# One decoder step on one core: inter-chunk products of gated linear attention for two heads per matmul, and a narrower causal mask

**Profiler page.** One profiled execution on the slowest core, in us unless ns is written; L12 is line 12 of the kernel. 1 busy time (PEld: TensorE's weight loads), 2 busy tenths in 40 slices (PEclk: granted clock), 3 DMA queues, 4 the chain that ended last, 5 costly groups with the idle time before them and its releaser, 6 DMA issues.

```text
span 2322.8 us, 43264 instructions
## 1 busy us (share of the span) xinstructions
PE 2247.9 (97%) x17964; PEld 2158.1 (93%) x17964; DVE 995.6 (43%) x1254; ACT 666.3 (29%) x1004; POOL 1135.9 (49%) x765
## 2 busy tenths in 40 slices
PE   7999999998999999999999999999999999999998
PEld 7989898987999999999998989888889999999997
DVE  3262744642454434312625357265234534442234
ACT  3222214342133222222423031233311422222234
POOL 4464545554744434444546545455456434434444
PEclk9999999999999999999999999999999999999999
DMA  5522316235242332233344241331443332222231
GB/s 140 143 56 71 79 46 131 74 91 148 83 130 84 89 90 82 75 88 100 83 118 101 55 103 46 66 124 43 142 123 114 98 91 84 87 86 76 86 97 57
DMA packets 371675, 213.76 MB, mean 92 GB/s; under 512 B 34338, under 2 KB 356998, under 8 KB 370770
## 3 DMA queue, kind: packets, MB, share of 16 engines
q1 hardware_dynamic: 369714, 205.11, 32.2%
q10 hardware_dynamic: 1824, 6.69, 0.8%
HBM read 195.88 MB, written 15.88 MB: 91 GB/s over the span
## 4 chain that ended last, share of the span: by engine, by line
PE 87%; DVE 5%; POOL 2%; ACT 2%; issue 2%; DMA 1%; SPq 0%; DVEq 0%; POOLq 0%; ACTq 0%
PE G L630 75%; PE M L1799 1%; POOL wL L576 1%; POOL wH L570 1%; PE M L1871 1%; PE M L1830 1%; PE M L717 1%; DMA d_V<-in_cache_v 1%; DVE MG L1955 1%; POOL sq L686 1%; PE M L1286 0%; PE M L737 0%; PE M L1595 0%; PE M L1269 0%; PE M L1318 0%
## 5 line engine op out<-in xcount | busy, mean ns | idle before, releaser
L630 PE MATMUL G<-xH,wH 128*128 128x272 f32 x3616 | 777.1, 296 | 22.7 <-DMA d_V<-in_cache_v 6.6
L630 PE MATMUL G<-xH,wL 128*128 128x272 f32 x3616 | 750.8, 289 | 0.0
L630 PE MATMUL G<-xL,wH 128*128 128x272 f32 x3616 | 749.3, 289 | 0.0
L622 POOL TENSOR_TENSOR wL<-raw,wH 128x1024 fp32r<-128x1024 f32 (+2 forms) x186 | 421.1, 2264 | 586.2 <-ACT wH L2051 290.4
L630 PEld LDWEIGHTS G<-xH,wH 128*128 128x128 f32 x3616 | 569.3, 189 | 55.9 <-issue 29.4
L630 PEld LDWEIGHTS G<-xL,wH 128*128 128x128 f32 x3616 | 571.6, 190 | 0.0
L630 PEld LDWEIGHTS G<-xH,wL 128*128 128x128 f32 x3616 | 568.2, 190 | 0.0
L570 POOL TENSOR_TENSOR wH<-raw,ones 128x512 fp32r<-128x512 f32 x240 | 267.1, 1133 | 482.2 <-PE G L630 476.9
L576 POOL TENSOR_TENSOR wL<-raw,wH 128x512 fp32r<-128x512 f32 x240 | 332.6, 1406 | 9.4
L550 ACT ACTIVATE wH<-raw 128x1024 fp32r<-128x1024 f32 (+2 forms) x116 | 105.7, 911 | 324.6 <-PE G L630 302.9
L2051 ACT ACTIVATE wH<-raw 128x1024 fp32r<-128x1024 f32 x82 | 87.0, 1061 | 325.8 <-PE G L630 325.8
(11 more groups left out here) (366 smaller groups left out, 2780.2 us busy)
## 6 DMA issues: line engine op xcount, KB each, us to landing
raw<-in_w_in SPq DMA_DIRECT2D x72, 512.0 KB, 3.9
raw<-in_w_gate SPq DMA_DIRECT2D x48, 512.0 KB, 4.0
raw<-in_w_ffn_gate SPq DMA_DIRECT2D x44, 512.0 KB, 3.8
raw<-in_w_ffn_up SPq DMA_DIRECT2D x44, 512.0 KB, 3.8
raw<-in_w_branch SPq DMA_DIRECT2D x24, 512.0 KB, 3.6
raw<-in_w_ffn_down SPq DMA_DIRECT2D x32, 384.0 KB, 3.4
raw<-in_w_ffn_down SPq DMA_DIRECT2D x32, 320.0 KB, 3.1
d_kr<-in_cache_k SPq DMA_DIRECT2D x32, 256.0 KB, 2.8
```

What stands on the lines that cost most here:

```text
L622: pool.tensor_tensor(wL[n % SPLIT][:, 0:kb(j), :], raw[n % RAW][:, 0:kb(j), :], wH[n % SPLIT][:, 0:kb(j), :].bitcast(F32), ALU.subtract).t ...
L630: mm = pe.matmul(G[:, slot, half, 0:HALF], w[n % SPLIT][:, wk, :], x[:, xk, half * HALF:(half + 1) * HALF], start=(start and at == 0 and w ...
```

**Old kernel.**

| what | value |
|---|---|
| time before, median of 3 runs (lowest to highest) | 2327.76 us (2323.2 to 2330.46) |
| profiled execution, its own time | 2324.61 us |
| profiled execution, span | 2322.8 us |
| granted TensorE clock, mean | 0.993 |
| TensorE busy | 2247.9 us (97%) |
| GpSimd busy | 1135.9 us (49%) |
| VectorE busy | 995.6 us (43%) |
| ScalarE busy | 666.3 us (29%) |

**Task.**

```python
# gated linear attention, per chunk of 64 tokens, 4 heads, key width 64, value width 128
A = jnp.where(mask, jnp.einsum('bhtd,bhsd->bhts', qg, kg), 0.0)
o = jnp.einsum('bhtd,bhdv->bhtv', qg, S) + jnp.einsum('bhts,bhsv->bhtv', A, vi)
S = jnp.exp(b_last)[..., 0, :, None] * S + jnp.einsum('bhsd,bhsv->bhdv', kd, vi)

# differential attention over the prompt, query blocks of 128 tokens, 2*4 heads of width 64
s = jnp.einsum('bqhd,bkhd->bhqk', qb, k).astype(jnp.float32) * scale
s = jnp.where(k_pos[None, :] <= qp[:, None], s, -jnp.inf)
a = jax.nn.softmax(s, axis=-1).reshape(B, H, 2, qb.shape[1], Lk)
w = a[:, :, 0] - lam * a[:, :, 1]
return jnp.einsum('bhqk,bkhv->bqhv', w, v32)
```

**Change tried.** In the linear attention the four products within the chunks now come first, one per head. Then each product with a state is made for a pair of heads at once: the moving operand and the destination have two blocks of 64 columns, 128 in all. Only the first head's matmul has `start=True`. In `scores` of the differential attention, the mask is written for the diagonal block alone in every query block; before, the first three query blocks wrote it over two blocks.

```diff
                     for hd in range(HEADS):
-                        pe.matmul(M[:, 1, hd * P:(hd + 1) * P], gv[:, i, hd, :], g_A[:, i % 2, hd, :], start=True, stop=False,
+                        pe.matmul(M[:, 1, hd * P:(hd + 1) * P], gv[:, i, hd, :], g_A[:, i % 2, hd, :], start=(hd == 0), stop=False,
                                   skip_group_check=True)
-                        for m in (n - 1, n):
-                            if m:
-                                t0 = m * CH
-                                mm = pe.matmul(M[:, 1, hd * P + t0 % P:hd * P + t0 % P + CH], g_S[:, m - 1, hd // 2, :],
-                                               g_qz[:, hd, t0:t0 + CH], start=False, stop=(m == n), skip_group_check=True)
+                    for m in (n - 1, n):
+                        for p in range(2 if m else 0):
+                            t0 = m * CH
+                            dst = M[:, 1, :].rearrange("p (h t) -> p h t", h=HEADS)[:, 2 * p:2 * p + 2, t0 % P:t0 % P + CH]
+                            mm = pe.matmul(dst, g_S[:, m - 1, p, :], g_qz[:, 2 * p:2 * p + 2, t0:t0 + CH],
+                                           start=False, stop=(m == n), skip_group_check=True)
                     mm.then_inc(s.g_o_ps, 1)
...
                     for m in range(2):
-                        if i < PT - 1:
-                            pe.matmul(M[:, m, i * P:(i + 2) * P].rearrange("p (o n) -> p o n", o=2), identR[:, :],
-                                      negR[:, :].unsqueeze(1).to_broadcast([P, 2, P]), start=True, stop=False,
-                                      skip_group_check=True)
-                        else:
-                            pe.matmul(M[:, m, i * P:(i + 1) * P], identR[:, :], negR[:, :], start=True, stop=False,
-                                      skip_group_check=True)
+                        pe.matmul(M[:, m, i * P:(i + 1) * P], identR[:, :], negR[:, :], start=True, stop=False,
+                                  skip_group_check=True)
```

**Estimate beforehand.** The prediction took TensorE to bound the kernel. Full tiles 5.2 us, first tiles 1.0 us and masks 1.7 us sum to 7.9 us; less about 0.7 us, this gave 2320.6 us, range 2315 to 2327.

**Outcome.** The kernel needs nearly the same time, 0.36% less.

| | before | after |
|---|---|---|
| median time | 2325.61 us (20 runs, 2319.94 to 2331.0) | 2316.11 us (20 runs, 2311.85 to 2320.14) |
| profiled execution, its own time | 2324.61 us | 2311.85 us |
| its span | 2322.8 us | 2310.0 us |
| its mean granted TensorE clock | 0.993 | 0.996 |

The ratio is 0.9964 with a 95% interval of 0.9956 to 0.9973: the kernel is 8.4 us faster by the ratio, between 6.3 and 10.2 us. By the medians it is 9.5 us.

A forecast was written before the change was run, and what follows sets the result against it.

The forecast's parts named there:

- The claim that TensorE bounds the kernel: Whole kernel: TensorE holds 87% of the chain that ended last, so its time saved in the mixers comes off the end.
- this term: Linear attention, full tiles: 2.62 us falls to 1.76 us, 0.86 us less, three tiles in two layers, 5.2 us.
- The first tile of a layer: Linear attention: it has half of the state products and saves about 0.5 us, twice, 1.0 us.
- The masks: Scores of the attention: two maps cost 0.17 us over one block against 0.24 us over two, 24 x 0.07 = 1.7 us.
- one step about them: Scores loop: where TensorE waits for VectorE, the mask is ahead of the maxima, so its saving of 0.07 us counts too.
- The 0.7 us taken off for the two separate blocks: Paired state products: a pass with separate blocks may run slower, or time turn into waits; about 0.7 us deducted.
- The strongest way to a slower kernel: Linear attention: strided blocks make 56 state records take 0.30 us, not 0.11 us, 10.6 us in all; over 0.3% slower 0.05.

**Why the prediction was right, and which terms were off.**

**The claim that TensorE bounds the kernel here holds.** The chain of waits goes through TensorE for 87% of the span before and 85% after. With each mask of the scores written four times in the kernel before, TensorE had 22.6 us more of records (an estimate from the starts), and the kernel became 19.7 us slower at an equal granted clock (23.5 us by the ratio of the runs). The rest, 2.8 us, went into four waits for VectorE.

**The main cause of the gain is that 56 of the 112 records of the products with the states are gone.** With two heads in one matmul a full tile of the linear attention takes 1.78 us in place of 2.62 us, and TensorE leaves the linear attention 3.08 us earlier in layer 0 and 3.07 us earlier in layer 1. With the pairs alone, the old masks put back, the kernel took 2315.62 us against 2325.71 us before and 2316.11 us with the whole change. With the new order alone, still one head per product, the same tile took 2.62 us as before and the time did not change (ratio 1.0001). So it is the count of records, not their order.

**The size of this term was right for a reason that was half right.** The forecast read 0.10 us for a record of 64 columns and 0.11 us for one of 128, and got 0.86 us for a full tile and 6.2 us in all; by the starts a full tile saves 0.85 to 0.90 us, and all tiles 6.15 us. The records of 64 columns in fact cost 0.108 to 0.112 us, the same as those of 128: the chain's split between the two kinds, which alternate, misled. The first tile of a layer was put at 0.5 us and gave 0.44 us.

**The masks were mis-sized, and one step about them failed in part.** The forecast had 24 x 0.07 = 1.7 us, and held that a mask counts even where TensorE waits for VectorE, since it stands ahead of the maxima in the same loop. With the masks alone changed, 20 of the 24 scores saved about 0.06 us each, 1.2 us in all. The other four, the first and the fifth of each layer, saved nothing: TensorE waits behind them for VectorE's work on the output of another mixer, which these masks don't delay. Those waits grew from 3.4 to 3.5 us a layer with the narrower masks, and shrank to 2.0 us with each mask written four times. The median with the masks alone changed was 2324.53 us, a ratio of 0.9997 that can't be told from 1 by itself.

**The 0.7 us taken off for the two separate blocks, or for time that turns into waits, was mostly not needed.** The paired records cost 0.111 us, the same as the contiguous records right before them, so the blocks cost nothing; the waits took about 0.3 us, four scores of 0.06 to 0.07 us. The strongest way to a slower kernel, 0.30 us for each paired record, did not happen.

**The time forecast, 2320.6 us, lies 4.5 us above the measured 2316.11 us.** Of this 2.2 us are the base: it was the median of three runs before, 2327.76 us, and 20 runs gave 2325.61 us. The other 2.3 us lie between the 7.2 us that were forecast and the 9.5 us of the medians. That 7.2 us lie so near the records' own sum is in part luck: the masks were put 0.5 us too high, and 0.7 us were taken off for blocks that cost nothing.

**The records sum to about 7.4 us (6.15 + 1.2), the forecast to 7.9 us before and 7.2 us after that deduction, and the ratio of the runs to 8.4 us (6.3 to 10.2).** They agree. The 8.3 us at an equal clock (7.6 to 8.9) lie a little above the 7.4 us; whether up to a microsecond more belongs to the change stays open. The 9.5 us of the medians and the 12.8 us between the two profiled spans also hold the granted clock of the runs that happened to be compared: 0.993 on average in the profiled run before, 0.996 in that after. In the profiled run before, the first panel matmuls of the mLSTM, the third token mixer, in layer 1 ran at a granted clock of 0.50 for 6 us, in the profiled run after at 1.00, and this stretch, where the change has no instruction, gave 3.9 us of the difference.

**What to carry to other kernels.**

When two small matmuls share their stationary matrix, count loads of that matrix and not moving columns: here a plain fp32 record with 128 weight columns took 0.11 us for 64 and for 128 moving columns alike, so joining two halved their cost, strided operand and destination included. This ends above 128 moving columns: with 272 the record took 0.229 us. Changing the order of the records without joining them gave nothing. Don't read the price of one kind from the chain where two kinds alternate or where only two records stand together; put many in a row, or compare the starts of what follows. For a gain of a few tenths of a per cent, compare the starts of instructions that both kernels share, and the granted clock around them, before reading anything from a single pair of spans.

**What the runs showed of the hardware that was not expected.**

The spread of the runs of one kernel goes for the most part with TensorE's mean granted clock. For the same kernel before, runs at a mean clock of 0.990 took 2328 to 2331 us and runs at 0.997 took 2318 us; a straight line accounts for 87% of the variance of its 29 runs, and the slope over all 87 runs is 1.65 us for 0.001. In the traces the lower level stands in several places where TensorE had just waited, as at the start of the mLSTM and where VectorE makes the low part of its output (`oL_m`), but not in each run.

The price of a plain fp32 record with 128 weight columns did not depend on its moving columns from 8 to 128 (0.108 to 0.112 us), and with 32 weight columns it fell to 0.032 us, with the same 4 rows and 32 moving columns. For the fp32r masks in a row of eight, by the chain, a record took 0.105 us with 128 moving columns and 0.119 us with 256; by the delay of the scores behind them six added ones cost 0.69 and 0.71 us, 0.115 and 0.118 us each. So halving their moving columns saves next to nothing in a long row. In a pair, as the kernel has them, it saved about 0.06 us.
